# Embedding stage of a streaming-encoder block: order of norm and gate steps, PSUM banks of the flips, and embedding weights by way of a bf16 copy in DRAM

## What was changed

The norm step of a number now stands ahead of the embedding gate (ScalarE) and the embedding multiplication (VectorE) of the same number. The flips of post2 take banks 0 and 1 in turn, embedding blocks the banks 2 to 7. The flips and their evictions follow a table of their own, FD_FLIP (tile 4 one step later, tile 7 one step earlier than before), and two norm steps move one step earlier. The embedding weights are cast once from f32 to a bf16 DRAM buffer by four DRAM-to-DRAM transfers (one for each column block, 2304 KB in bf16) on the GpSimd queue during pairs 3, 9, 15 and 21, and are loaded from it on the SyncE queue, between the reloads of X. `used_up` only moves.

```diff
--- before.py
+++ after.py
@@ -52,8 +52,9 @@
 MIX_PACE = [("one", n // 2) if n % 2 == 0 else ("two", n // 2) for n in range(20)]
-FD_ONE = {0: 0, 3: 1, 6: 2, 9: 3, 12: 4, 14: 5, 16: 6, 18: 7, 20: 8}
-FD_TWO = {1: 0, 4: 1, 8: 2, 10: 3, 13: 4, 15: 5, 17: 6, 19: 7, 21: 8, 23: 9}
+FD_ONE = {0: 0, 3: 1, 6: 2, 9: 3, 12: 4, 14: 5, 16: 6, 17: 7, 19: 8}
+FD_TWO = {1: 0, 4: 1, 8: 2, 10: 3, 13: 4, 15: 5, 17: 6, 18: 7, 20: 8}
+FD_FLIP = {8: 0, 10: 1, 13: 2, 15: 3, 18: 4, 19: 5, 21: 6, 22: 7}
@@ -170,6 +171,7 @@
     cm_d = din("cm", [128, 512])
     out_d = nc.dram_tensor("out", [NTOK, D], F32, kind="ExternalOutput").ap()
     x1_d = nc.dram_tensor("x1s", [NTOK, D], F32, kind="Internal").ap()
+    w_pleb = nc.dram_tensor("w_pleb", [4, 128, 9216], BF16, kind="Internal").ap()
     arena = nc.alloc_sbuf_tensor("arena", [128, ARENA // 4], F32)
     banks = [nc.alloc_psum_tensor(f"bank{i}", [128, 512], F32) for i in range(8)]
@@ -284,6 +286,8 @@
     ld_wal, ld_wq = flag("ld_wal"), flag("ld_wq")
     ld_w = [flag(f"ld_w{j}") for j in range(6)]
     ld_mix = flag("ld_mix")
+    ld_ple = {(s, a): flag(f"ld_ple{s}_{a}") for s in range(4) for a, _ in PLE_PARTS[s]}
+    cast_ple = [flag(f"cast_ple{s}") for s in range(4)]
     ld_xs = [flag(f"ld_xs{j}") for j in range(3)]
     ld_g = [flag(f"ld_g{j}") for j in range(4)]
     ld_p = [flag(f"ld_p{j}") for j in range(2)]
@@ -323,6 +327,8 @@
     def loaded(name):
         n = PLAN[name][2]
+        if name[0] == "ple":
+            return ld_ple[name[1:]], n
         return (ld_mix if name in (("mix", 0), ("mix", 3)) else ld_w[n % 6]), n
     def hT_keys(half):
@@ -356,6 +362,27 @@
     def slot_of(st, n, m):
         return st.slots[(5 * n + m) % len(st.slots)]
+    def used_up(name):
...
+        return [("ep", name[1] * 8 + 7)]
+
     where = {}
@@ -365,7 +392,7 @@
     def tensor(pe):
         w = Met(pe)
-        heads, other, dense, little, every, low = Turn([0, 1, 2, 3]), Turn([4, 5, 6, 7]), Turn([0, 1, 2]), Turn([3, 4, 5, 6, 7]), Turn(list(range(8))), Turn([0, 1, 2, 3])
+        heads, other, dense, little, every, low, side = Turn([0, 1, 2, 3]), Turn([4, 5, 6, 7]), Turn([0, 1, 2]), Turn([3, 4, 5, 6, 7]), Turn(list(range(8))), Turn([0, 1]), Turn([2, 3, 4, 5, 6, 7])
         emptied = {}
         def fill(turn, key, by, *by_key):
@@ -656,10 +683,10 @@
                     down(cbk, part, i)
         def fd_step():
-            j = FD_TWO.get(pace["n"], -1)
+            i = FD_FLIP.get(pace["n"])
             pace["n"] += 1
-            if j >= 2:
-                post_flip("post2", low, j - 2, xn2)
+            if i is not None:
+                post_flip("post2", low, i, xn2)
         pace["n"] = 0
         for at_, (part, i) in enumerate(FD_LAST):
@@ -670,8 +697,8 @@
         def embed(i, s):
             n = s * 8 + i
-            bp = fill(every, ("ep", n), emul, n)
-            bg = fill(every, ("eg", n), egate, n, "in")
+            bp = fill(side, ("ep", n), emul, n)
+            bg = fill(side, ("eg", n), egate, n, "in")
             for a, b in PLE_PARTS[s]:
                 wt = k3(weights(("ple", s, a)), b - a)
                 w.wait_ge(*loaded(("ple", s, a)))
@@ -1032,10 +1059,10 @@
             a.activation(out=st[:, 2:3], in_=st[:, 1:2], func=AF.Exp, scale=-0.5).then_inc(lrs.sem, lrs.up("rs", i))
         for m, (i, s) in enumerate(PLE_FIRST):
+            fd_step()
             embed_gate(m, i, s, False)
             if m > 0:
                 embed_square(m - 1)
-            fd_step()
         for i in range(8):
             embed_gate(16 + i, i, 2, True)
             embed_square(15 + i)
@@ -1310,12 +1337,12 @@
                 w.wait_ge(fl, 3, j)
                 v.reduce_sum(out=stats[:, j, 0:1], in_=ssqp[:, j, :], axis=AX).then_inc(psum.sem, psum.up(stage, j))
-        def post_two(stage, j, gi, out, parts, whole, xn_s, came):
-            if j >= 2:
-                i = j - 2
-                for half in range(2):
-                    w.wait_ge(mm, stage, i, half)
-                    norm_evict(bank(stage, i, half), half, gi, out(i), pev, stage, i, half)
+        def post_evict(stage, i, gi, out):
+            for half in range(2):
+                w.wait_ge(mm, stage, i, half)
+                norm_evict(bank(stage, i, half), half, gi, out, pev, stage, i, half)
+
+        def post_two(stage, j, parts, whole, xn_s, came):
             if j < 8:
                 w.wait_ge(prs, stage, "rs", j)
                 w.wait_ge(*came(j))
@@ -1335,7 +1362,9 @@
             if what == "one":
                 post_one("post1", j, msq)
             else:
-                post_two("post1", j, 1, lambda i: hT2[:, :, i * 128:(i + 1) * 128], lambda j: [(m1[j], m1[j], xs[j % 3])], m1, xn1, lambda j: (ld_xs[j % 3], j))
+                if j >= 2:
+                    post_evict("post1", j - 2, 1, hT2[:, :, (j - 2) * 128:(j - 1) * 128])
+                post_two("post1", j, lambda j: [(m1[j], m1[j], xs[j % 3])], m1, xn1, lambda j: (ld_xs[j % 3], j))
         for cbk, i in MIX_BLOCKS:
             w.wait_ge(mm, "mx", cbk, i)
@@ -1432,14 +1461,16 @@
                 ff_evict(cbk, i)
         def fd_step():
-            j1, j2 = FD_ONE.get(pace["n"]), FD_TWO.get(pace["n"])
+            j1, j2, i = FD_ONE.get(pace["n"]), FD_TWO.get(pace["n"]), FD_FLIP.get(pace["n"])
             pace["n"] += 1
             if j1 is not None:
                 post_one("post2", j1, fsq)
             if j2 is not None:
-                post_two("post2", j2, 2, lambda i: hT3[i],
+                post_two("post2", j2,
                          lambda j: [(X[j][:, 0:1536], m2[j], X[j][:, 0:1536]), (X[j][:, 1536:2048], tl[j], X[j][:, 1536:2048])],
                          X, xn2, lambda j: (ld_X[j], 0))
+            if i is not None:
+                post_evict("post2", i, 2, hT3[i])
         pace["n"] = 0
         for at_, (part, i) in enumerate(FD_LAST):
@@ -1551,6 +1582,15 @@
             w.wait_ge(fev, cbk, 7)
             gain(2, cbk)
+        def embed_weights(s, a):
+
+            lo, hi, _, older = PLAN["ple", s, a]
+            for key in used_up(older):
+                w.wait_ge(mm, *key)
+            w.wait_ge(cast_ple[s], 0)
+            fl, n = loaded(("ple", s, a))
+            sp.dma_start(out=at(RING_LO + lo, hi - lo, BF16), in_=w_pleb[s][:, a * 512:a * 512 + (hi - lo) // 2]).then_inc(fl.sem, fl.up(n, by=16))
+
         def back(i):
             w.wait_ge(spilled[i], 0)
             sp.dma_start(out=X[i], in_=x1_d[i * 128:(i + 1) * 128, :]).then_inc(ld_X[i].sem, ld_X[i].up(0, by=16))
@@ -1561,14 +1601,21 @@
         back(2)
         w.wait_ge(mm, "fd", 3, 1, 7)
         back(3)
+        embed_weights(0, 0)
         w.wait_ge(mm, "fd", 3, 2, 7)
         back(4)
+        embed_weights(0, 10)
+        embed_weights(1, 0)
         back(5)
         w.wait_ge(mm, "fd", 3, 3, 7)
         back(6)
+        embed_weights(1, 7)
         back(7)
         w.wait_ge(fev, 3, 7)
         gain(2, 3)
+        for s in (2, 3):
+            for a, _ in PLE_PARTS[s]:
+                embed_weights(s, a)
         def store(i, c0, c1):
             sp.dma_start(out=out_d[i * 128:(i + 1) * 128, c0:c1], in_=X[i][:, c0:c1]).then_inc(stored[i].sem, stored[i].up(c0, by=16))
@@ -1587,27 +1634,6 @@
     def pool(g):
         w = Met(g)
-
-        def used_up(name):
...
-            return [("ep", name[1] * 8 + 7)]
         def load(name, src):
             lo, hi, _, older = PLAN[name]
@@ -1686,14 +1712,14 @@
             product_sums(up, n)
             if n + 3 < PAIRS:
                 load(("ffs", n + 3), w_ffu[7 + n])
+                if n % 6 == 3 and n < 24:
+                    s = n // 6
+                    g.dma_start(out=w_pleb[s], in_=w_ple[s], max_dma_last_dim=8192).then_inc(cast_ple[s].sem, cast_ple[s].up(0, by=16))
             elif n == PAIRS - 2:
                 load(("fd", 0, 0), w_fd[0][:, 0:5632])
         for c in range(4):
             for part in range(0 if c else 1, 4):
                 load(("fd", c, part), w_fd[c][:, part * 5632:(part + 1) * 5632])
-        for s in range(2):
-            for a, b in PLE_PARTS[s]:
-                load(("ple", s, a), w_ple[s][:, a * 512:b * 512])
         blocks = PLE_FIRST + [(i, s) for s in (2, 3) for i in range(8)]
         def embed_gain(m):
@@ -1707,9 +1733,6 @@
             g.tensor_tensor(out=out, in0=src, in1=gbs[s], op=ALU.mult).then_inc(egain.sem, egain.up(m))
         for m, (i, s) in enumerate(blocks):
-            if (i, s) == (7, 0) or (i, s) == (7, 1):
-                for a, b in PLE_PARTS[s + 2]:
-                    load(("ple", s + 2, a), w_ple[s + 2][:, a * 512:b * 512])
             if m > 0:
                 embed_gain(m - 1)
```

More of the change, by code:

```diff
@@ L357, in slot_of @@
         return st.slots[(5 * n + m) % len(st.slots)]
+    def used_up(name):
+        kind = name[0]
+        if kind in "vo":
+            return [(kind, name[1] * 8 + m) for m in range(8)] + ([("s", name[1] * 2 + 1)] if kind == "v" else [])
+        if kind == "conv":
```

(14 more changed lines are left out.)

## The computation

```python
h = rms_norm(x, g_pre_mix)                      # token mixing (conv + gated linear attention)
...
x = x + rms_norm(mix @ w_mix_out, g_post_mix)
h = rms_norm(x, g_pre_ffn)                      # SwiGLU, D_FF = 5632
f = (silu(h @ w_ff_gate) * (h @ w_ff_up)) @ w_ff_down
x = x + rms_norm(f, g_post_ffn)                 # "post2" in the kernel
h = rms_norm(x, g_pre_ple)                      # its flips and evictions: hT3
e = sigmoid(h @ w_ple_gate) * (p @ w_ple_proj)  # the embedding stage: 2048x2048 and 256x2048
x = x + rms_norm(e, g_post_ple)
```

## The kernel as it stood

| | |
|---|---|
| time, median of 3 | 1951.1 us |
| the profiled execution | 1951.39 us, span 1949.9 us (slowest core) |
| PE busy | 1886.4 us, 97% |
| DVE, ACT, POOL busy | 47%, 30%, 16% |
| chain that ended last | PE 91%, DMA 5%, DVE 1%, issue 1%, ACT 1% |
| queue of GpSimd (q0 software) | 38816 packets, 137.44 MB written, 43.7% of 16 engines |
| queue of SyncE (q1 hardware) | 10988 packets, 55.13 MB, 8.9% of 16 engines |
| weight load w_ffu, issue to landing | 1024 KB in 9.9 us (x44) |
| weight load w_fd | 1408 KB in 13.5 us (x16) |
| weight load w_mix | 2048 KB in 23.1 us (x4) |
| w_ple, 8 loads | landing after 9.1 to 28.4 us, median 15.7; first issued at 1763.6 us |

### One profiled run, no edit

The page is one execution under the profiler, slowest core; times in us unless marked ns, Lnnn a source line. Parts: engine busy times, 40 slices in busy tenths (PEclk is TensorE's granted clock), DMA queues, the critical chain, the costliest instruction groups (busy, mean ns, idle before and its releaser), DMA issues.

```text
span 1949.9 us, 27185 instructions; the slowest of 8 cores (1943.3 to 1949.9 us)
## 1 busy us (share of the span) xinstructions
PE 1886.4 (97%) x9616; PEld 896.6 (46%) x9616; DVE 922.8 (47%) x1424; ACT 578.1 (30%) x1158; POOL 304.9 (16%) x305
## 2 busy tenths in 40 slices
PE   5999999999999999999999999999999999998896
PEld 3644455544444444444444444444444444444342
DVE  5736666534555456316565556556551101115416
ACT  4644545200212221125512222222220101005645
POOL 0010112000112211100022222223221000000233
PEclk9999999999999999999999999999999999999998
DMA  9840222742645574767565546536538455468154
GB/s 241 223 69 1 44 44 39 114 76 33 94 79 87 87 114 83 130 123 195 162 108 87 93 71 114 87 65 108 87 66 131 78 86 80 75 130 180 31 98 173
DMA packets 49936, 194.30 MB, mean 100 GB/s; under 512 B 3435, under 2 KB 4843, under 8 KB 43788
## 3 DMA queue, kind: packets, MB, share of 16 engines
q0 software_dynamic: 38816, 137.44, 43.7%
q1 hardware_dynamic: 10988, 55.13, 8.9%
HBM read 313.20 MB, written 16.78 MB: 169 GB/s over the span
## 4 chain that ended last, share of the span: by engine, by line
PE 91%; DMA 5%; DVE 1%; issue 1%; ACT 1%; DVEq 0%; SPq 0%; ACTq 0%; POOLq 0%
PE bank L383 90%; DMA arena<-xp 2%; DMA arena<-x 1%; PE bank L389 1%; DMA arena<-w_ple 1%; DMA arena<-w_fd 1%; DVE arena L1068 1%; ACT arena L738 0%; DVE arena L1466 0%; DVE arena L1096 0%; DVE arena L1109 0%; DVEq L1716 0%; ACT arena L893 0%; DVE arena L1323 0%; ACT arena L1010 0%
## 5 line engine op out<-in xcount | busy, mean ns | idle before, releaser
L383 PE MATMUL bank<-arena 128*128 128x512 bf16 (+2 forms) x8896 | 1853.1, 369 | 24.9 <-DVE arena L1068 11.9
L383 PEld LDWEIGHTS bank<-arena 128*128 128x128 bf16 (+1 forms) x8896 | 850.3, 98 | 994.7 <-issue 51.2
L1141 DVE TENSOR_TENSOR arena<-arena 128x1024 bf16<-128x1024 bf16 x280 | 191.7, 706 | 71.9 <-PE bank L383 48.9
L843 ACT ACTIVATE arena<-bank 128x512 f32<-128x512 f32 x168 | 100.2, 596 | 354.3 <-PE bank L383 347.9
L879 ACT ACTIVATE arena<-bank 128x512 bf16<-128x512 f32 x64 | 38.1, 595 | 351.8 <-DVE arena L1428 267.1
L1428 DVE TENSOR_TENSOR arena<-bank,arena 128x512 f32<-128x512 f32 x32 | 22.1, 691 | 251.9 <-PE bank L383 251.7
L1663 POOL TENSOR_TENSOR arena<-arena 128x512 f32<-128x512 f32 x56 | 71.9, 1285 | 310.1 <-ACT arena L843 310.0
L1265 DVE TENSOR_TENSOR arena<-bank,arena 128x512 f32<-128x512 f32 x56 | 38.5, 687 | 155.1 <-ACT arena L849 87.0
L1068 DVE TENSOR_TENSOR arena<-bank,arena 128x1024 bf16<-128x1024 bf16 x64 | 74.9, 1215 | 13.3 <-PE bank L389 13.3
L1666 POOL TENSOR_TENSOR arena<-arena 128x512 f32<-128x512 f32 x56 | 71.3, 1274 | 26.7 <-ACT arena L843 25.2
L389 PE MATMUL bank<-arena 128*128 128x128 bf16 x656 | 50.3, 226 | 21.3 <-DVE arena L1096 18.9
(11 more groups left out here) (118 smaller groups left out, 1041.0 us busy)
## 6 DMA issues: line engine op xcount, KB each, us to landing
arena<-w_ffu POOLq DMA_DIRECT2D x44, 1024.0 KB, 9.9
arena<-w_gate POOLq DMA_DIRECT2D x24, 1024.0 KB, 9.8
arena<-w_fd POOLq DMA_DIRECT2D x16, 1408.0 KB, 13.5
arena<-x SPq DMA_DIRECT2D x16, 1024.0 KB, 19.9
arena<-w_conv POOLq DMA_DIRECT2D x8, 1536.0 KB, 13.9
arena<-xp SPq DMA_DIRECT2D x8, 1024.0 KB, 16.2
arena<-w_mix POOLq DMA_DIRECT2D x4, 2048.0 KB, 23.1
x1s<-arena SPq DMA_DIRECT2D x8, 1024.0 KB, 6.2
```

The costliest lines, as they stand in the source:

```text
L383: ins = pe.matmul(out, lhsT=l, rhs=r, start=(start and j == 0), stop=(stop and j == len(pairs) - 1), skip_group_check=again)
L843: a.activation(out=out, in_=bank(st.tag, n, key)[:, :], func=AF.Copy).then_inc(prod.sem, prod.up(st.tag, n, name))
L1141: v.tensor_tensor(out=slot_of(st, n, m), in0=x, in1=y, op=op).then_inc(wsum.sem, wsum.up(st.tag, n, m))
```

## Timing with the edit

About level: a run takes 0.28% more time than it did.

The change makes the kernel slower: 1957.0 us median against 1951.9 us of the kernel before in the same session, a ratio of 1.0028 with a 95% interval of 1.0019 to 1.0037.

A forecast was written before the change was run, and what follows sets the result against it. TensorE was taken to bound the kernel, with 13.6 us of waits in the embedding stage. About 10 us won there and 2 us lost to copies gave 1951.1 - 10 + 2 = 1943 us, range 1936 to 1954.

The forecast's parts named there:

- The wait for embedding weights, 5.4 us: Embedding stage: bf16 halves what a load reads and its queue is clear of GpSimd's work; 4 to 5 us won.
- Most of the wait of 5.7 us for an eviction: Embedding stage: norm steps ahead of gates and banks not shared with flips remove most of TensorE's wait; 4 us won.
- The clock would give 2 us back: Embedding stage: granted clock of 0.62 and 0.70 after the long wait loses about 2.5 us; 2 us won.
- The copies would cost 0.5 us each: SwiGLU stage: each copy takes 20 to 26 us ahead of the next pair's load, mostly hidden; 2 us lost together.
- The room: SwiGLU stage: a load has about two pairs, each 12.2 us of matmuls, beyond its own 10 us.
- The rival: SwiGLU stage: copies delay loads, TensorE stops 4 us or more at each of four; 1957 us, chance of slower 0.15.

## Afterwards

### Why the prediction was wrong

The prediction was 1943 us with a range of 1936 to 1954 us, 10 us won in the embedding stage and 2 us lost to the copies of its weights in the SwiGLU stage; measured were 1957.0 us against 1951.9 us.

The main cause is a detail of the change that was not priced at all: in VectorE's step the evictions of the flips went from ahead of the add and the scale to behind them. With that alone put back the kernel took 1948.2 us, 0.9991 of the time before, where the whole change stands at 1.0028; the stretch from the last down-projection load to the end shrank from 223.7 to 217.0 us, against 222.9 us in the kernel before. So the late evictions eat all that was to be won in the embedding stage and leave the loss of the copies uncovered. This loss, 2.9 to 4.7 us in the SwiGLU stage on the four cores that it hits, makes up most of what the kernel is slower than before: the slowest core spends 860.3 us there instead of 855.6 us.

- *The wait for embedding weights, 5.4 us, would be won nearly whole (4 to 5 us).* Right by itself: with the bf16 copies alone that stretch fell from 222.9 to 217.9 us in the mean of the cores. In the whole change it is gone from the list of waits as well, but the time is not won, since TensorE then waits for the eviction of tile 4. Without the copies, and with the new steps, the stretch was 224.1 us, so in the whole change the early weights bring 0.4 us there, less than single cores differ.
- *Most of the wait of 5.7 us for an eviction would go, 4 us won.* This is the step that failed. Blocks and flips (the transposes of a normed tile) were taken to be held apart by banks and order, and the place of the eviction within its step was not read. The eviction of tile 4 starts 17.6 us after its flip is done (4.4 us in the kernel before), behind the add of tile 7 and the scale of tile 6, and the next flip waits 9.6 us; an embedding block waits another 3.9 us for a bank. Undoing the order of gates and norm steps alone gave 1955.3 us, giving the flips four banks again 1954.9 us: neither is the cause, and the banks only decide who waits. But the forecast fails here even with the evictions put back: the flip of tile 5 then still waits 7.2 to 7.4 us on every core. The eviction stands behind an embedding multiplication that waits 5.34 us for ScalarE's gate, as it stood behind one that waited 6.61 us in the kernel before, and neither the order nor the banks took that away. New order, banks and step tables (the numbers at which norm steps and flips fall), with the evictions ahead, are worth about 1 us (217.9 us with the copies alone, 217.0 us with all).
- *The clock would give 2 us back.* It gave nothing back. After the 9.6 us wait the granted clock is 0.50 and then 0.62: 16 transposes took 2.14 us where 16 take 1.06 us at full clock, and the 36 matmuls of the next two blocks took 10.03 us where 36 take 7.93 us; with the 18 after the 3.9 us wait, 5.52 instead of 4.05 us, that is 4.7 us (each of these matmul rows lacks one record; the weight loads show 36 and 18). The kernel before lost 4.4 us: 2.7 us after its wait of 5.7 us (6.78 instead of 4.05 us), the only dip that the prediction counted, and 1.6 us after its wait for weights, where 26 matmuls took 7.37 us.
- *The copies would cost 0.5 us each, 2 us together.* Too small: the four cost 2.9 to 4.7 us on four cores and nothing on the other four, and 2.3 to 3.9 us of it come with the first. A copy of 2304 KB took 30.2 to 33.1 us from issue to landing on the slowest core, where 20 to 26 us were taken, and the pair load in line behind the first landed after 28.6 us. The room was read too wide as well: it was taken as two pairs, 24 us, beyond the load's own 10 us, and TensorE stopped 27.0 us after the issue, the load's own time included. Cut in quarters, the same bytes cost 0.2% less (1.0008 against 1.0028), and no load took longer than 19.0 us. The Trainium skill says in "DMA: Bandwidth & Descriptors", section Queues, rings and completion order, that on each DMA engine descriptors are consumed in ring order. The traces agree, as a load issued 10.3 us after the copy lands behind it, at 1081.0 against 1075.1 us.
- *The rival, 1957 us from TensorE stopping 4 us or more at each of four copies.* Its number came true by chance: a core that is hit loses 2.3 to 3.9 us at the first copy and 0.2 to 1.6 us at the other three together, and the rest is a gain that did not come.

What stays open: what decides which cores the copies hit. The new step tables, under which tile 4 is flipped one step later, were never undone by themselves. No run has evictions ahead and copies in quarters together; if the two gains add up, 1948.2 us less 3.9 us give an estimate of about 1944 us.

### What to carry to other kernels

Read a change of order down to the place of each instruction within a step of an in-order engine: whatever frees a buffer for the busiest engine goes ahead of work that waits for a third engine. A wait taken away is won only if the next thing in the chain is early too; undo each part alone before adding up gains. A large prefetch in the queue of a tight ring of loads should be cut so that one piece and the load behind it fit into the time that the ring leaves a load (27 us here). Before a difference between two traces is put down to a change, look for dips of the clock in the stretch.

### What the runs showed of the hardware

- A short wait can cost clock or not. Ahead of the copies TensorE waits 2.3 us and 2.4 us for evictions, near 930 and 965 us, in all kernels. On some cores the clock stays at 1.00, on others it falls to 0.50 and costs 1.5 to 1.7 us, after either wait or both. From the first SwiGLU load to the last down-projection load this alone makes 853.9, 855.6 or 857.2 us, and it is not bound to a kernel: two such dips are there on the cores 2 and 6 of the whole change and on core 5 of the kernel without the copies.
- The copies hit one core of every two neighbours. Set load by load of TensorE's weights against a core without stops, from 1000 us on, they cost the cores 0 to 7 of the whole change 0, 3.4, 2.9, 0, 4.7, 0, 0 and 4.1 us. On the cores that lost, a copy took 29.3 to 33.1 us from issue to landing and the load behind the first one 28.2 to 29.0 us; on the others 24.3 to 28.3 us and 24.7 to 25.8 us, less than the 27 us at which TensorE stops. In the four other kernels with uncut copies one core of a pair lost 3.0 to 5.5 us and its neighbour at most 1.9 us, but for one pair that lost 5.9 and 3.6 us. The Trainium skill, "HBM Reference", section Specifications, says that the two cores of a pair share the bandwidth of their memory. That fits, but no run here had a core without its neighbour.
- VectorE and GpSimd stood in each other's way when both worked from SBUF:

```profile
1807.05 3.48 DVE L1350 SCALAR_TENSOR_TENSOR arena<-arena 128x1536 f32<-128x1536 f32 x2
...
1807.28 2.70 POOL L1733 TENSOR_TENSOR arena<-arena 128x512 f32<-128x512 f32 x1 [77.02 <-DVE arena L1487]
```

The two adds take 2.47 us elsewhere and GpSimd's multiplication 1.26 us; here the second add is 1.0 us and the multiplication 1.44 us longer. It comes where an add follows straight behind the embedding multiplication that starts GpSimd. With an eviction between the two, as in the kernel before and in the step of tile 4 with the evictions ahead, the adds take 2.47 us. The Trainium skill, "SBUF — State Buffer", section SBUF: two separate sides, calls the port pair of these two engines an exclusive lock that is held for a whole instruction. By that rule GpSimd, whose record starts at 1807.28 us, gets to work when the first add ends, near 1808.8 us, and the second add when GpSimd is done; the trace agrees, with GpSimd's end at 1809.98 us and that of the adds at 1810.53 us.
